# Adding x to z in SBUF by an accumulating load, instead of adding z to a copy of x in the output rows

**Trace summary.** The page is one execution under the profiler, slowest core; times in us unless marked ns, Lnnn a source line. Parts: engine busy times, 40 slices in busy tenths (PEclk is TensorE's granted clock), DMA queues, the critical chain, the costliest instruction groups (busy, mean ns, idle before and its releaser), DMA issues.

```text
span 1518.6 us, 27935 instructions; the slowest of 8 cores (1507.4 to 1518.6 us)
## 1 busy us (share of the span) xinstructions
PE 1397.3 (92%) x8546; PEld 707.4 (47%) x8546; DVE 987.1 (65%) x1934; ACT 795.5 (52%) x1795; POOL 526.4 (35%) x619
## 2 busy tenths in 40 slices
PE   2778988888989779999999999999999999999997
PEld 2345554454545434444454454454444444444453
DVE  3468676677787648727837847846846746756871
ACT  1557676677777646516625625625634634634631
POOL 1235335264455344313323323323322323322321
PEclk9889999899999889999999999999999999999999
DMA  8596834878764479670041031031031031022004
GB/s 228 175 238 138 154 71 87 173 142 160 138 102 64 67 109 175 108 161 14 15 83 15 4 85 24 1 84 29 0 84 28 1 84 23 6 60 33 15 6 66
DMA packets 46498, 123.40 MB, mean 81 GB/s; under 512 B 13601, under 2 KB 23039, under 8 KB 46032
## 3 DMA queue, kind: packets, MB, share of 16 engines
q0 software_dynamic: 21584, 53.84, 23.7%
q1 hardware_dynamic: 24548, 67.68, 17.8%
q10 hardware_dynamic: 220, 0.09, 0.0%
HBM read 104.99 MB, written 54.24 MB: 105 GB/s over the span
## 4 chain that ended last, share of the span: by engine, by line
PE 78%; DVE 7%; issue 7%; POOL 3%; ACT 2%; DMA 1%; DVEq 0%; SPq 0%; POOLq 0%; ACTq 0%
PE ps L1626 40%; PE ps L1643 19%; PE ps L530 5%; PE ps L630 5%; DVE mx L1011 1%; POOL win L1357 1%; PE ps L579 1%; ACT P L820 1%; DVE attn_sb L1033 1%; DVE z L1076 1%; PE ps L1612 1%; POOL win_tmp L1357 1%; PE ps L520 1%; DVE mixT L1063 1%; PE ps L619 1%
## 5 line engine op out<-in xcount | busy, mean ns | idle before, releaser
L1807 DVE SCALAR_TENSOR_TENSOR cc<-ps,cwb,cc 128x510 f32<-128x510 f32 x704 | 482.4, 742 | 162.8 <-ACT cc L1719 160.6
L1626 PE MATMUL ps<-xT,W_up 128*128 128x512 bf16 x2176 | 472.4, 379 | 1.1 <-DVE x1nT_m L1796 0.7
L1719 ACT ACTIVATE cc<-ps,cwb 128x510 f32<-128x510 f32 x352 | 273.5, 777 | 301.7 <-PE ps L1626 295.8
L1931 POOL TENSOR_TENSOR a_sb<-cc,cc 128x510 bf16<-128x510 f32 x176 | 225.6, 1282 | 433.1 <-ACT cc L1726 433.1
L1626 PEld LDWEIGHTS ps<-xT,W_up 128*128 128x128 bf16 x2176 | 212.8, 98 | 257.8 <-issue 2.1
L1643 PE MATMUL ps<-W_dn,a_sb 128*128 128x512 bf16 (+1 forms) x1408 | 309.9, 380 | 0.0
L1643 PEld LDWEIGHTS ps<-W_dn,a_sb 128*128 128x128 bf16 (+1 forms) x1408 | 150.0, 108 | 147.4 <-issue 2.9
L820 ACT ACTIVATE P<-ps,nm 128x256 bf16<-128x256 f32 (+2 forms) x264 | 120.6, 472 | 96.1 <-DVE nm L1015 67.8
L1304 POOL TENSOR_TENSOR stat<-stat,mhalf 128x1 f32<-128x1 f32 (+1 forms) x103 | 65.6, 637 | 281.6 <-DVE stat L416 281.0
L630 PE MATMUL ps<-W_o,mixT 128*128 128x512 bf16 x528 | 136.9, 407 | 23.9 <-DVE mixT L1063 23.7
L530 PE MATMUL ps<-xT,W_in 128*128 128x512 bf16 x576 | 140.8, 390 | 5.1 <-issue 3.4
(11 more groups left out here) (206 smaller groups left out, 1479.4 us busy)
## 6 DMA issues: line engine op xcount, KB each, us to landing
y_prompt<-z POOLq DMA_DIRECT2D x56, 512.0 KB, 5.8
x<-xp SPq DMA_DIRECT2D x32, 512.0 KB, 9.7
x_in<-y_prompt SPq DMA_DIRECT2D x28, 512.0 KB, 4.2
W_up<-w_up POOLq DMA_DIRECT2D x16, 384.0 KB, 7.1
W_dn<-w_down POOLq DMA_DIRECT2D x2, 2816.0 KB, 53.4
W_up<-w_in SPq DMA_DIRECT2D x8, 640.0 KB, 7.4
W_up<-w_o SPq DMA_DIRECT2D x8, 512.0 KB, 7.7
y_prompt<-z POOLq DMA_DIRECT2D x8, 504.0 KB, 5.5
```

The source lines that it names most:

```text
L1626: ins = pe.matmul(out=bank(t, bk), lhsT=up_weights(t, hv, j, c), rhs=t.x1nT[:, c, :], start=(c == 0), stop=(c == 7))
L1719: act.activation(out=t.cc[k % 2][hv][:, 0:WOUT], in_=bank(t, GV[k % 2][hv])[:, 2:512], func=AF.Identity, bias=t.cwb[:, ch, 3:4], scale=t.c ...
L1807: dve.scalar_tensor_tensor(out=c, in0=bank(t, GV[k % 2][hv])[:, i:i + WOUT], scalar=t.cwb[:, hv * NJ + j, i:i + 1], in1=c, op0=ALU.mult, o ...
L1931: pool.tensor_tensor(out=t.a_sb[:, j, 0:WOUT], in0=c[0][:, 0:WOUT], in1=c[1][:, 0:WOUT], op=ALU.mult).then_inc(s.a_mul, 1)
```

**Timings so far.**

| what | value |
|---|---|
| time, median of 3 | 1516.91 us |
| the profiled execution, span of its slowest core | 1518.6 us |
| PE, DVE, ACT, POOL busy | 1397.3, 987.1, 795.5, 526.4 us |
| HBM read, written | 104.99 MB, 54.24 MB |
| mixer stage, 116 to 566 us: PE busy, share of the DMA engines | 388.76 of 450 us, 0.66 |
| its six copies of x to y_prompt from 110 us on: median from issue to landing | 19.4 us |
| the longest waits from 110 to 566 us | POOL for DVE stat 215.0, ACT for DVE nm 57.1, DVE for POOL stat 29.6, ACT for PE 27.8 us; no wait for a DMA in the list, which goes down to 0.2 us |
| first FFN tail | its first down product at 644 us, W_dn issued at 567.3 and 568.3 us, landed within 45.9 to 61.0 us |
| issues of the last six z stores | 502.16, 520.03, 533.71, 545.73, 556.73, 564.50 us |
| ScalarE's squares of the last block, into the z buffer used two blocks before | 558.45 and 560.41 us |

**Task.**

```python
h = rms_norm(x, g_pre_mix)
q, k, v, u = mixer_projection(h, w_in, b_in)
attn = window_attention_prompt(q, k, v, sinks, slopes)
pool = multiscale_pool(u, 0, w_pool, pool_scale)
mix = jnp.concatenate([rms_norm(attn, g_attn_out), rms_norm(pool, g_pool_out)], axis=-1) @ w_o
x = x + rms_norm(mix, g_post_mix)          # the addition that the change moves
up = rms_norm(x, g_pre_ffn) @ w_up
x = x + rms_norm(conv_ffn(up_ext, conv_w, conv_b, w_down), g_post_ffn)
```

**Patch.** The copies of x to y_prompt and to the scratch tensor are gone. GpSimd loads each block's rows of x from HBM onto z in SBUF with an accumulating DMA, and SyncE waits for it and stores the sum with a plain DMA. These stores stand in SyncE's queue between its loads of x, one for each slot, and the last one stands ahead of SyncE's drain at the stage's end.

```diff
@@ -241,8 +241,7 @@
         s.mhalf = sem("mhalf")
         s.d_kvu = sem("d_kvu")
         s.d_const = sem("d_const")
-        s.d_fillb = sem("d_fillb")
-        s.d_fill = [sem("d_fill0"), sem("d_fill1")]
+        s.d_zx = [sem("d_zx0"), sem("d_zx1")]
         s.d_wup = [sem("d_wup0"), sem("d_wup1"), sem("d_wup2"), sem("d_wup3")]
         s.n_xb = sem("n_xb")
         s.n_xT = sem("n_xT")
@@ -1327,19 +1326,16 @@
         pool.wait_ge(s.es, p + 1)
         pool.tensor_tensor(out=t.den[p % 2][:], in0=t.den[p % 2][:], in1=t.es[p % 2][:], op=ALU.add).then_inc(s.den, 1)
 
-    def store(p):
+    def add_x(p):
 
         B = ORD[p]
         z = t.z[p % 2]
         pool.wait_ge(s.z, 2 * p + 2)
         if B == 0:
-            pool.wait_ge(s.d_fillb, 32)
-            pool.dma_start(out=d.x1[0:NS, :], in_=z[0:NS, :], accum_op=ALU.add).then_inc(s.d_z[p % 2], 16)
-            pool.dma_start(out=d.x1[112:128, :], in_=z[112:128, :], accum_op=ALU.add).then_inc(s.d_z[p % 2], 16)
+            pool.dma_start(out=z[0:NS, :], in_=d.xs, accum_op=ALU.add).then_inc(s.d_zx[p % 2], 16)
+            pool.dma_start(out=z[112:128, :], in_=d.meta, accum_op=ALU.add).then_inc(s.d_zx[p % 2], 16)
         else:
-            sn = super_of(B)
-            pool.wait_ge(s.d_fill[sn % 2], 16 * ((sn + 1) // 2))
-            pool.dma_start(out=d.y_prompt[(B - 1) * 128:B * 128, :], in_=z[:], accum_op=ALU.add).then_inc(s.d_z[p % 2], 16)
+            pool.dma_start(out=z[:], in_=d.xp[(B - 1) * 128:B * 128, :], accum_op=ALU.add).then_inc(s.d_zx[p % 2], 16)
 
     def sums(sn, idx):
 
@@ -1430,7 +1426,7 @@
         if norm_after_slot(p) is not None:
             a_pow(norm_after_slot(p))
         if p > 0:
-            store(p - 1)
+            add_x(p - 1)
         if p + 1 < NSLOT:
             den_sum(p + 1)
         if p == 0:
@@ -1463,7 +1459,7 @@
             st.out_p += 3
     last = NSLOT - 1
     g_pow(last)
-    store(last)
+    add_x(last)
 
 
 def mix_sp(sp, d, t, s, st):
@@ -1481,10 +1477,16 @@
         sp.wait_ge(s.win, 2 * (c + 5)) if c < 4 else sp.wait_ge(s.wo_ready, c - 3)
         sp.dma_start(out=t.stage[c % 4][:, 0:1024], in_=d.w_o[c * 128:(c + 1) * 128, :]).then_inc(s.d_wo[c % 4], 16)
 
-    def prefill(sn):
-        if sn > 2:
-            sp.wait_ge(s.d_fill[sn % 2], 16 * ((sn - 1) // 2))
-        sp.dma_start(out=d.y_prompt[(sn - 1) * 512:sn * 512, :], in_=d.xp[(sn - 1) * 512:sn * 512, :]).then_inc(s.d_fill[sn % 2], 16)
+    def store(p):
+
+        B = ORD[p]
+        z = t.z[p % 2]
+        sp.wait_ge(s.d_zx[p % 2], z_dmas(p))
+        if B == 0:
+            sp.dma_start(out=d.x1[0:NS, :], in_=z[0:NS, :]).then_inc(s.d_z[p % 2], 16)
+            sp.dma_start(out=d.x1[112:128, :], in_=z[112:128, :]).then_inc(s.d_z[p % 2], 16)
+        else:
+            sp.dma_start(out=d.y_prompt[(B - 1) * 128:B * 128, :], in_=z[:]).then_inc(s.d_z[p % 2], 16)
 
     load_win(0)
     load_win(1)
@@ -1524,9 +1526,6 @@
     sp.dma_start(out=t.g_post_mix_bc[:], in_=d.g_post_mix.partition_broadcast(128)).then_inc(s.d_gpm, 16)
     for a in range(9, 13):
         load_x(a)
-    prefill(1)
-    sp.dma_start(out=d.x1[0:NS, :], in_=d.xs).then_inc(s.d_fillb, 16)
-    sp.dma_start(out=d.x1[112:128, :], in_=d.meta).then_inc(s.d_fillb, 16)
     sp.dma_start(out=t.sel[0:120].rearrange("p t g b -> p (t g b)"), in_=d.c_sel).then_inc(s.d_spl, 16)
     for r in range(2):
         sp.dma_start(out=t.spl[0:120, r, :], in_=d.spool[r * 8:(r + 1) * 8].rearrange("b r c -> (b r) c")).then_inc(s.d_spl, 16)
@@ -1540,28 +1539,29 @@
     sp.dma_start(out=d.v_sample[:, 127, :], in_=t.z0[0:NS, 128:256]).then_inc(s.d_new, 16)
     sp.dma_start(out=d.pool_sample[:, 14, :], in_=t.z0[0:NS, 256:768]).then_inc(s.d_new, 16)
     load_x(13)
-    prefill(2)
-    for a in range(14, 33):
-        if a == 21:
+    for q in range(1, NSLOT):
+        store(q - 1)
+        a = q + 13
+        if q == 10:
             sp.wait_ge(s.s_out, 2)
             for h in range(8):
                 sp.dma_start(out=t.attn0[0:NS, h * 64:(h + 1) * 64], in_=t.o_hb[h * 16:(h + 1) * 16, :]).then_inc(s.d_attns, 16)
-        load_x(a)
-        if a in (17, 19, 21, 24, 27, 30):
-            prefill((17, 19, 21, 24, 27, 30).index(a) + 3)
-
-    sp.wait_ge(s.pool_mm, POS[0] + 1)
-    sp.dma_start(out=t.g_pre_ffn_bc[:], in_=d.g_pre_ffn.partition_broadcast(128)).then_inc(s.d_gpre, 16)
-    sp.wait_ge(s.d_z[POS[0] % 2], z_dmas(POS[0]))
-    sp.wait_ge(s.d_z[POS[4] % 2], z_dmas(POS[4]))
-    for a in range(33, 37):
-        sp.wait_ge(s.a_xb, a - 3)
+        if a < 33:
+            load_x(a)
         if a == 33:
-            sp.dma_start(out=t.x[a % 4][0:2, :], in_=d.x1[126:128, :]).then_inc(s.d_x[a % 4], 16)
-            sp.dma_start(out=t.x[a % 4][2:128, :], in_=d.y_prompt[0:126, :]).then_inc(s.d_x[a % 4], 16)
-        else:
-            r = 128 * (a - 33) - 2
-            sp.dma_start(out=t.x[a % 4][:], in_=d.y_prompt[r:r + 128, :]).then_inc(s.d_x[a % 4], 16)
+            sp.wait_ge(s.pool_mm, POS[0] + 1)
+            sp.dma_start(out=t.g_pre_ffn_bc[:], in_=d.g_pre_ffn.partition_broadcast(128)).then_inc(s.d_gpre, 16)
+            sp.wait_ge(s.d_z[POS[0] % 2], z_dmas(POS[0]))
+            sp.wait_ge(s.d_z[POS[4] % 2], z_dmas(POS[4]))
+        if 33 <= a < 37:
+            sp.wait_ge(s.a_xb, a - 3)
+            if a == 33:
+                sp.dma_start(out=t.x[a % 4][0:2, :], in_=d.x1[126:128, :]).then_inc(s.d_x[a % 4], 16)
+                sp.dma_start(out=t.x[a % 4][2:128, :], in_=d.y_prompt[0:126, :]).then_inc(s.d_x[a % 4], 16)
+            else:
+                r = 128 * (a - 33) - 2
+                sp.dma_start(out=t.x[a % 4][:], in_=d.y_prompt[r:r + 128, :]).then_inc(s.d_x[a % 4], 16)
+    store(NSLOT - 1)
     sp.wait_ge(s.d_new, 48)
 
 
```

**After the run.** Run time went up by 1.7%.

The changed kernel takes 1541.05 us (median of 4 runs, 1540.78 to 1541.95) against 1515.95 us for the kernel before (median of 4): the ratio is 1.0166, with a 95% interval of 1.0153 to 1.0178. It is 25 us slower.

A forecast was written before the change was run, and what follows sets the result against it. Compute engines waiting for each other, then a gapless PE, were taken to bound the kernel, not transfers. PE's 5.5 us stand at the barrier on 1516.9, with 0 to 2 for the last slots, gave 1522.5 us, range 1516.5 to 1528.

The forecast's parts named there:

- The barrier: Mixer stage's end: SyncE's drain awaits the last add, ACT and DVE start 7 us later, PE stands about 5.5 us.
- Everything behind it is PE without gaps, so nothing is given back: FFN stage behind the barrier: PE runs without gaps, so the 5.5 us stand stays in the total.
- The copies of x are off the path, and I give their absence nothing: Mixer stage: no wait for a transfer from 110 to 566 us, so removing the copies gains 0 us.
- strongest way to the other side: Mixer stage: 33 MB less copy traffic takes some 8 us away, ending near 1514 us; chance of faster 0.08.
- Steady slots and last slots: Mixer stage's z chain: about 12 us within 18 us of room costs nothing; last slots, room near 12.7, 0 to 2 us.
- W_dn in time: FFN stage: W_dn moves along with the later start and still lands before its use, adding no time.

**Why the prediction was wrong.**

The prediction was 1522.5 us (1516.5 to 1528), slower by 5.5 us. The direction and the place were right; the time was 1541.05 us.

**Main cause of the outcome.** The last block's store made SyncE wait, ahead of the barrier, for the last accumulating load of x. ACT and DVE started the FFN late, PE filled its four banks and stood 8.5 us, and after that restart a pair of cores or more ran at a granted clock of 0.81 for 162 us. With this one store moved behind the barrier the changed kernel took 1509.0 us, and had neither the gap nor any stretch at 0.81; with a wait that made PE stand 7.5 to 9.3 us put into the kernel before, that kernel took 1547.7 to 1550.4 us in four of five runs.

**The barrier: right in mechanism, too small in size.** The prediction said that SyncE's drain would hold ACT and DVE back and that PE would stand 5.5 us once its four banks were full. PE did 32 matmuls and stood 8.48 us on core 0. Two terms were short. For the last add about 6 us to landing were assumed, and it took 7.9 us on core 0 and 7.3 to 8.6 us on the others, although core 0's median over the stage is 6.0 us. And PE was to go on 2.3 us after ACT's first cc (566.3 - 564.04), but went on 3.1 us after it (562.75 - 559.65). The granted clock also fell to 0.5 while PE stood and came back 2.7 us after the restart (core 4), so that the gap cost 10.1 us on this core, which did not get 0.81.

**"Everything behind it is PE without gaps, so nothing is given back": the step that failed.** Nothing was given back, but the FFN stage was taken to run at the same speed as before, with no term for a lower clock in the sum. On most cores it ran slower: a core with the 0.81 stretch took 992.4 us from its first FFN product to its end, one without it 967.9 us. These 24.5 us are nearly the whole loss of 25 us, as the gap and what the mixer stage gained nearly cancel. Nothing in the rows of the kernel before shows such a stretch, so it was not to be read there; but a gap ahead of a stage in which all cores run dense matmuls was the place to allow for more than its own length, and the range, to 1528, had no room for it.

A page bears on this level of the clock. The Trainium skill, "TensorE: Matmul & The Clock Gate", in its first part, The HAM clock gate, states a third state of 13/16 (0.8125) by a peak-current limiter, which takes a whole die some 5 to 20 us after a third core of it begins dense matmuls, and holds while the load lasts. The value agrees with the records here, 0.8125, and so does the start: in the profiled runs 0.81 began 5.9 to 8.9 us after PE had gone on with dense matmuls. In the executions counted here the rest does not: it comes to pairs of cores and not to the whole die (in the profile of the changed kernel 6 and 7 had it, 4 and 5 hadn't), and it ends after 162 us while the same load goes on for 800 us. And with the last store moved behind the barrier, all eight cores ran the same dense matmuls without it, in six runs.

**"The copies of x are off the path, and I give their absence nothing": wrong, by some 9 us.** The slowest core's first FFN product came 12 to 14 us earlier after the change. With the copies issued again at their old places, the kernel with the moved store took 1518.33 us instead of 1509.0. That no wait for a DMA stood in the list of the slowest core was true from 110 us on, but it didn't show that the copies cost nothing. That core, core 5, had a gap of 6.7 us in PE at 268 us that the profile puts down to nothing ("issue"), and core 6 one of 5.9 us; after the change no core has one. Whether the copies made these gaps wasn't tried: with the copies put back beside the new stores the loss was of another kind, an 8.0 us wait of ACT for the store of a z. The prediction had named such a gain, some 8 us, as the strongest way to the other side, and gave a faster kernel a chance of 0.08. The gain came in nearly its size, and the gap and the lower clock outweighed it.

**Steady slots and last slots: right.** The prediction gave the new chain of add and store no cost in a steady slot and 0 to 2 us in the last ones. The add took 6.0 us and the store 3.0 us to land (medians of core 0). In the last slots ACT now waits for stores of z three times, 10.1 us in all on core 0, but the last six blocks take 59.7 us from the first's issue (491.25) to the last's (550.99), where core 0 before took 59.8 us (498.09 to 557.92).

**W_dn in time: right.** The prediction had the weights of the FFN's second product still land before their use. From 600 to 760 us PE waits 1.9 us on core 0 and 4.0 us on core 4, as much as the 4.0 us on core 5 before, all for DVE's xb and none of it for weights.

The sum that holds, in the profiled spans: 1518.6 us, less 11.8 us in the mixer stage (some 9 of them likely the copies, by the run that puts them back), plus 10.1 us by the gap, gives the 1516.9 us of core 4. On core 0 it is 1518.6 - 13.6 + 10.1 + 24.5 = 1539.6 us.

**What to carry to other kernels.**

A transfer that a queue's engine waits for ahead of a stage barrier is a wait of every engine behind that barrier: move the last one across, as one moved store here was worth 32 us (1541.05 to 1509.0). A gap in PE ahead of a long dense stretch on all cores may cost several times its length (34.6 us here for one of 8.5), so look at the granted clock after it, core by core, before the time is put down to anything else. And don't call transfers free because no engine waits for them in a list: copies of 16.8 MB, read and written once, that no engine of the profiled core seemed to wait for, were worth some 9 us. Look as well for gaps that the profile puts down to nothing, and compare the cores with each other.

**What was not expected of the hardware.**

- A granted clock of 0.8125 for 161.5 to 162.8 us, the same length on both cores of a pair to 0.01 us, in every profiled case. A core that got it in the changed kernel ended some 24 us later.
- It followed PE gaps of 5.4 to 6.3 us (1 of 12 pairs), 7.5 to 9.3 us (9 of 20), 7.7 to 9.1 us (8 of 16) and 7.6 to 10.8 us (8 of 16); without a gap it came to 0 of 24 pairs in the kernel with the moved store, to 0 of 72 in the kernel before, and to 1 of 36 in the kernel with the copies put back, whose run wasn't profiled. Which pair is struck in a run isn't explained: gaps of 9.07, 9.16, 9.19 and 10.78 us went by without it. Both cores of a struck pair had come back to full clock within 0.2 to 2.7 us of each other, if 0.81 began on both at once, but no run showed that this decides it. Whether a gap of 2 to 4 us is harmless wasn't tried.
- The same accumulating load of 512 KB took 7.3 to 8.6 us at the stage's end, against a median of 6.0 us on core 0.
- With the copies of x put back, a plain store of 512 KB took up to 8.6 us to land on core 0 of that kernel, against a median of 3.6 us.
